# Opening of a two-block transformer kernel: order of the first loads, and where two transposes are done

## The edit

SyncE's queue is put in another order: tile 0 of x, the identity, the first w_in unit, tile 1 of x, the second w_in unit, then the eight row sets that it loads; before, it was the identity, both tiles of x, the row sets and the w_in units. The five row sets that ScalarE loads get a semaphore of their own, and are turned alone into their columns; the turn of all rows comes ahead of chunk 0 tile 1, and its copy after the fourth low part on VectorE. TensorE turns tile 1 of x between the two halves of chunk 0 tile 0 instead of after it. ScalarE casts the second weight unit after squaring tile 1, before it waits for that tile's inverse root, instead of ahead of the squaring. Filling matmuls (`keep_running`): three more ahead of the first turn, and eleven instead of nine ahead of the first chunk.

```diff
@@ -423,13 +423,14 @@
         first_input = {}
 
 
-        def norm_act(act, u, src, xn=xn, sq=sq, dst_stat=0, ready=None, by_row=False):
+        def norm_act(act, u, src, xn=xn, sq=sq, dst_stat=0, ready=None, by_row=False, between=lambda t: None):
 
             for t in range(T):
                 if ready is not None:
                     ready(t)
                 nc.scalar.activation(sq[:, t], src[:, t], ACT.Square,
                                      accum_out=stat[:, dst_stat + t:dst_stat + t + 1]).then_inc(sem(f"ss_{u}"), 1)
+                between(t)
                 act.wait_ge(sem(f"rstd_{u}"), t + 1)
                 to, x_ = xn[:, t], src[:, t]
                 if by_row:
@@ -579,12 +580,16 @@
                                       (high[:, k - k0], low[:, k - k0]), k == 0, k == KD - 1)
             mm.then_inc(full[ring], 1)
 
-        def rounded_linear(pe, u, name, rings, order, ahead_of={}):
+        def rounded_linear(pe, u, name, rings, order, ahead_of={}, between_halves={}):
 
             def x_ready(t, half):
+                if half and (at[0], t) in between_halves:
+                    between_halves[at[0], t]()
                 pe.wait_ge(sem("x_low"), COUNT_FROM[u] + 2 * t + half + 1)
             rest = range(2, parts_of(name)[-1][0] + 1)
+            at = [0]
             for c, t in order + [(c, t) for c in rest for t in range(T)]:
+                at[0] = c
                 if (c, t) in ahead_of:
                     ahead_of[c, t]()
                 rounded_chunk(pe, name, c, t, rings[t], x_ready)
@@ -596,18 +601,24 @@
                                            rowsmall[:, 416:420], rowsmall[:, 420:428])
 
         gain_c = cols[:, P + 2:P + 2 + KD]
+        FIRST_ROWS = 5
+        n_first = COL[ROWS[FIRST_ROWS][0]]
 
         def row_dma(eng, name, r):
             src = A[name]
             axes = "abc"[:len(src.shape)]
             flat = src.rearrange(" ".join(axes) + " -> (" + " ".join(axes) + ")") if len(axes) > 1 else src
-            eng.dma_start(rows_in[COL[name]:COL[name] + r, :], flat.rearrange("(r c) -> r c", c=P)).then_inc(sem("rows_in"), 16)
+            first = COL[name] < COL[ROWS[FIRST_ROWS][0]]
+            eng.dma_start(rows_in[COL[name]:COL[name] + r, :], flat.rearrange("(r c) -> r c", c=P)) \
+                .then_inc(sem("first_rows_in" if first else "rows_in"), 16)
 
         def start_sp(sp):
+            sp.dma_start(X[:, 0], A["x"][0, 0:P]).then_inc(sem("x0_in"), 16)
             sp.dma_start(const[:, 0:P], A["const_table"][:, 0:P]).then_inc(sem("ident_in"), 16)
-            for t in range(T):
-                sp.dma_start(X[:, t], A["x"][0, t * P:(t + 1) * P]).then_inc(sem(f"x{t}_in"), 16)
-            for name, r in ROWS[5:]:
+            stream(sp, [units[0][0]])
+            sp.dma_start(X[:, 1], A["x"][0, P:S]).then_inc(sem("x1_in"), 16)
+            stream(sp, [units[1][0]])
+            for name, r in ROWS[FIRST_ROWS:]:
                 row_dma(sp, name, r)
 
         def second_sp(sp):
@@ -629,7 +640,7 @@
             sp.dma_start(const[:, n_const2:], A["const_table"][:, n_const2:]).then_inc(sem("const2_in"), 16)
 
         def start_act_dma(act):
-            for name, r in ROWS[:5]:
+            for name, r in ROWS[:FIRST_ROWS]:
                 row_dma(act, name, r)
 
         def start_pool(pool):
@@ -640,14 +651,25 @@
 
         def start_pe(pe):
             pe.wait_ge(sem("ident_in"), 16)
-            pe.wait_ge(sem("rows_in"), 16 * len(ROWS))
+            keep_running(pe, 3, width=P)
+            pe.wait_ge(sem("first_rows_in"), 16 * FIRST_ROWS)
+            ps = fill(pe, "D", "first_cols")
+            nc.tensor.transpose(ps[:, 0:n_first], rows_in[0:n_first, :], ident[0:n_first, 0:n_first]).then_inc(full["D"], 1)
+
+        def other_cols_pe(pe):
+            pe.wait_ge(sem("rows_in"), 16 * (len(ROWS) - FIRST_ROWS))
             ps = fill(pe, "D", "cols")
             nc.tensor.transpose(ps[:, 0:NROWS], rows_in[0:NROWS, :], ident[0:NROWS, 0:NROWS]).then_inc(full["D"], 1)
 
         def start_dve(dve):
+            ps = take(dve, "D", "first_cols")
+            nc.vector.tensor_copy(cols[:, 0:n_first], ps[:, 0:n_first]).then_inc(moved["D"], 1)
+            await_moved(dve, "first_cols")
+
+        def other_cols_dve(dve):
             ps = take(dve, "D", "cols")
-            nc.vector.tensor_copy(cols[:, 0:NROWS], ps[:, 0:NROWS]).then_inc(moved["D"], 1)
-            dve.wait_ge(moved["D"], 1)
+            nc.vector.tensor_copy(cols[:, n_first:NROWS], ps[:, n_first:NROWS]).then_inc(moved["D"], 1)
+            await_moved(dve, "cols")
 
         ang = view(11392, 8, 64)
 
@@ -733,9 +755,10 @@
 
         def mixA_pe(pe):
             norm_pe(pe, "a", tiles=(0,))
-            keep_running(pe, 9, width=P)
+            keep_running(pe, 11, width=P)
             rounded_linear(pe, "a", "w_in", "AD", [(0, 0), (0, 1), (1, 0), (1, 1)],
-                           {(0, 1): lambda: norm_pe(pe, "a", tiles=(1,))})
+                           {(0, 1): lambda: other_cols_pe(pe)},
+                           between_halves={(0, 0): lambda: norm_pe(pe, "a", tiles=(1,))})
             if "B" in phases:
                 norm_pe(pe, "m", memx)
 
@@ -871,9 +894,8 @@
             def ready(t):
                 if t:
                     part_high_act(act, "w_in", 0)
-                    part_high_act(act, "w_in", 1)
                 act.wait_ge(sem(f"x{t}_in"), 16)
-            norm_act(act, "a", X, ready=ready)
+            norm_act(act, "a", X, ready=ready, between=lambda t: part_high_act(act, "w_in", 1) if t else None)
             for n in (2, 3):
                 part_high_act(act, "w_in", n)
             for c in range(5):
@@ -985,6 +1007,7 @@
             norm_split_dve(dve, "a", "attn_norm_g", 1)
             part_low_dve(dve, "w_in", 2)
             part_low_dve(dve, "w_in", 3)
+            other_cols_dve(dve)
             rotary_dve(dve)
             for c in range(5):
                 w_ = min(512, IN1 - c * 512)
@@ -3115,7 +3138,7 @@
             cut = unit_at[f"moe.d.{MIDDLE - 1}.{EPQ - 1}"] + 1 if "C" in phases and "O" in phases else 0
 
             few = min(8, cut)
-            stream(sp, names[:few // 2])
+            stream(sp, names[2:few // 2])
             second_sp(sp)
             stream(sp, names[few // 2:few])
             small_sp(sp)
```

## The program it belongs to

```python
h = rms_norm(x, attn_norm_g[l])        # x * rsqrt(mean(x*x) + eps) * gain
proj = h @ w_in[l]                     # [256, 1024] @ [1024, 2496]
c_q, c_kv, k_pe, rq, rk, rv, rg = jnp.split(proj, split_points, axis=-1)
# latent attention on c_q, c_kv, k_pe; chunked retention on rq, rk, rv, rg; w_out and residual
# then cross attention to a memory, a mixture of 32 experts, and a second layer pair with its own mixers
```

## Baseline

| what | before |
|---|---|
| median of 3 runs | 1242.4 us (1242.03 to 1242.45) |
| profiled execution, its own time | 1242.87 us |
| its span in the profile | 1241.1 us |
| TensorE matmul busy | 1135.4 us (91%) |
| VectorE busy | 750.5 us (60%) |
| ScalarE busy | 302.0 us (24%) |
| chain that ended last | PE 77%, DMA 10%, DVE 8%, SPq 2%, ACT 1% |
| granted TensorE clock, mean | 0.976 of full speed |
| moved by DMA | 247.34 MB, mean 199 GB/s |

### One profiled run, no edit

How to read it: one execution, slowest core, us unless ns; L and a number is a source line. 1 busy time by engine, 2 the same in 40 slices (tenths; PEclk the granted TensorE clock), 3 DMA queues, 4 the chain that set the end, 5 groups by cost and what they waited for, 6 DMA issues and landing times.

```text
span 1241.1 us, 20211 instructions
## 1 busy us (share of the span) xinstructions
PE 1135.4 (91%) x8575; PEld 861.6 (69%) x8575; DVE 750.5 (60%) x1209; ACT 302.0 (24%) x515; POOL 96.0 (8%) x88
## 2 busy tenths in 40 slices
PE   6999999999676779999999999899998889999998
PEld 5878847865333334996588888667878775788886
DVE  5678754442120115664788778677856457887785
ACT  5556234310010004333200000425345322000000
POOL 2011000000000000020000000000210541000000
PEclk9999999999897889999999999999899999999999
DMA  9650357189999998543855650334200428655600
GB/s 343 216 204 34 127 198 286 51 338 420 421 419 421 421 421 330 183 144 131 276 181 192 204 189 15 103 136 168 99 2 4 139 64 279 224 173 179 202 1 34
DMA packets 106944, 247.34 MB, mean 199 GB/s; under 512 B 7217, under 2 KB 61632, under 8 KB 94434
## 3 DMA queue, kind: packets, MB, share of 16 engines
q1 hardware_dynamic: 106660, 245.84, 54.3%
q0 software_dynamic: 144, 0.15, 0.1%
q10 hardware_dynamic: 46, 0.01, 0.0%
HBM read 244.93 MB, written 1.05 MB: 198 GB/s over the span
## 4 chain that ended last, share of the span: by engine, by line
PE 77%; DMA 10%; DVE 8%; SPq 2%; issue 2%; ACT 1%; POOL 0%; DVEq 0%
PE bank L502 16%; PE bank L504 16%; PE bank L503 16%; DMA arena<-expert_w_gate 6%; PE bank L360 5%; PE bank L1463 3%; PE bank L1478 2%; SPq L315 2%; PE bank L2605 2%; DMA const<-expert_w_gate 2%; PE bank L2586 1%; DMA arena<-cross_w_q 1%; DVE ring_w_rounded L548 1%; PE bank L2477 1%; PE bank L1916 1%
## 5 line engine op out<-in xcount | busy, mean ns | idle before, releaser
L502 PE MATMUL bank<-work_rounded,work_rounded 128*128 128x512 f32 (+2 forms) x792 | 311.1, 393 | 10.4 <-DVE work_rounded L1850 5.2
L504 PE MATMUL bank<-work_rounded,work_rounded 128*128 128x512 f32 (+2 forms) x792 | 305.4, 386 | 0.0
L503 PE MATMUL bank<-ring_w_rounded,work_rounded 128*128 128x512 f32 (+2 forms) x704 | 271.8, 386 | 0.0
L502 PEld LDWEIGHTS bank<-work_rounded,work_rounded 128*128 128x128 f32 x792 | 148.8, 188 | 40.1 <-issue 8.2
L504 PEld LDWEIGHTS bank<-work_rounded,work_rounded 128*128 128x128 f32 x792 | 148.7, 188 | 28.0
L503 PEld LDWEIGHTS bank<-ring_w_rounded,work_rounded 128*128 128x128 f32 x704 | 132.9, 189 | 23.7 <-issue 0.7
L1357 ACT ACTIVATE arena<-bank 128x256 f32<-128x256 f32 x52 | 20.0, 384 | 413.0 <-PE bank L504 336.6
L1463 PE MATMUL bank<-arena 128*32 128x256 f32 x864 | 69.1, 436 | 45.7 <-DMA arena<-expert_w_gate 29.3
L1850 DVE TENSOR_TENSOR ring_w_rounded<-arena,work_rounded 128x1024 fp32r<-128x1024 f32 x84 | 102.9, 1225 | 2.9
L1849 DVE CAST work_rounded<-arena 128x1024 fp32r<-128x1024 f32 (+1 forms) x140 | 93.8, 670 | 0.3
L1463 PEld LDWEIGHTS bank<-arena 128*32 128x32 f32 x864 | 36.4, 125 | 72.4 <-issue 59.0
(11 more groups left out here) (431 smaller groups left out, 1632.1 us busy)
## 6 DMA issues: line engine op xcount, KB each, us to landing
arena<-expert_w_gate SPq DMA_DIRECT2D x27, 1024.0 KB, 26.1
arena<-expert_w_up SPq DMA_DIRECT2D x27, 1024.0 KB, 23.5
arena<-expert_w_down SPq DMA_DIRECT2D x26, 1024.0 KB, 26.7
arena<-ffn_w_gate SPq DMA_DIRECT2D x22, 1024.0 KB, 5.5
arena<-ffn_w_up SPq DMA_DIRECT2D x22, 1024.0 KB, 8.1
arena<-ffn_w_down SPq DMA_DIRECT2D x22, 1024.0 KB, 5.2
arena<-hy_w_in SPq DMA_DIRECT2D x12, 856.0 KB, 7.1
arena<-w_in SPq DMA_DIRECT2D x8, 1024.0 KB, 13.6
```

The source lines that it names most:

```text
L502: nc.tensor.matmul(out, lhsT[0], rhs[0], start=first, stop=False)
L503: nc.tensor.matmul(out, lhsT[0], rhs[1], start=False, stop=False)
L504: return nc.tensor.matmul(out, lhsT[1], rhs[0], start=False, stop=last)
```

## On the chip

The edit hardly moved the run time (-0.45%).

| what | before | after |
|---|---|---|
| median | 1242.4 us (1241.78 to 1243.03, 5 runs) | 1235.99 us (1234.92 to 1237.09, 5 runs) |
| profiled execution | 1242.87 us, span 1241.1 | 1235.44 us, span 1233.6 |
| TensorE matmul busy | 1135.4 us | 1138.0 us |
| granted TensorE clock, mean | 0.976 | 0.978 |
| chunk 0 tile 1 begins | 23.19 us | 20.72 us |

The ratio is 0.9955, 95% interval [0.9944, 0.9967]: 0.45% faster, where 0.16% was forecast. The opening gave about 2.5 us of the 6.4. The other 4 us came from a place that the change does not touch, 950 us later.

A forecast was written before the change was run, and what follows sets the result against it. The prediction took the first 24 us to be bound by the first weights' load, cast and VectorE's splits, then TensorE. An opening 2.0 us shorter gave 1242.4 - 2.0 = 1240.4 us, range 1238.8 to 1242.2.

The forecast's parts named there:

- The opening: First 24 us: turning tile 1 between halves removes TensorE's 1.63 us wait; chunk 0 tile 1 at 21.2 us, 2.0 sooner.
- Tile 0 and the first rows: In the opening, VectorE's first split waits for tile 0, whose squaring should start about 0.6 us sooner than 5.61 us.
- way to a slower end: Five first row sets compete with bulk loads, land some 4 us late, delay the first turn: 1244.0 us; chance slower 0.06.
- The first weights: In the opening, their load no longer queues behind tile 1 and the rows, so is over some 3 us earlier.
- The fills: Ahead of the first chunk: four more filling instructions cost 0.9 us; TensorE begins that chunk between 13.9 and 15.2 us.
- The gain lasts: Behind the opening: TensorE hardly waits and releases later streams, so the 2.0 us gain lasts to the end.
- the sum: Whole kernel: the opening's gain taken from the time before, 1242.4 - 2.0 = 1240.4 us.

## Afterwards

### Why the prediction was wrong

The main cause of the measured outcome is one stop of TensorE, 3.72 us long near 977 us, that the change removes by luck. TensorE waited there for the next block of its own program, which came only behind a 1 MB weight load; the change moves the places where that program is cut into blocks. Of 6.4 us (1242.4 to 1235.99), about 4 come from there and about 2.5 from the opening.

- **The opening.** The prediction said that the second tile's turn between the halves would take away 1.63 us of waiting on TensorE, and that chunk 0 tile 1 would begin at 21.2 us, 2.0 us sooner (1.1 to 2.6). It began at 20.72 us, 2.47 us sooner. With the turn put back behind the chunk it began at 22.58 us. The mechanism holds, and the size lies within the bounds given.
- **Tile 0 and the first rows.** The squaring of tile 0 began 1.12 us sooner (4.49 for 5.61 us), where 0.6 was said. VectorE's first split gained 0.75 us (9.40 for 10.15): the turn of the first rows waited for their load until 7.95 us, while tile 0 had been scaled by 7.76 us. The prediction's way to a slower end, first rows that land late among bulk loads, so came true in a small form. The first weights, said to be over some 3 us earlier, were so by only 0.68 us: their cast on ScalarE waited for them until 9.70 us, for 10.38 before.
- **The fills.** Four more filling matmuls ahead of the first chunk were said to cost 0.9 us and the first chunk to begin between 13.9 and 15.2 us. The 22 matmuls took 4.39 us, 0.34 us more than the 18 before, and the chunk began at 14.08 us.
- **The gain lasts.** The prediction expected the lead of the opening to last to the end. With all of the change but the shift that it gives to TensorE's program (22 instructions, below), VectorE's instructions came between 1.8 and 2.6 us sooner than before all the way from 30 to 974 us, as was said. In the changed kernel this lead swung between 0.8 and 4.2 us and was 2.68 us just ahead of the stop; with the shift alone it swung between -1.4 and 2.2 us, so the swings belong to the shift.
- **The step that failed** is the sum, 1242.4 - 2.0 = 1240.4 us: it took the rest of the kernel as fixed, with the opening's lead handed on unchanged. But the change also puts 22 instructions more into TensorE's program. That program comes in while it runs, in 16 KB blocks on a DMA queue (70 packets, 1.15 MB). Before, one block came only when a 1 MB weight load had passed, and TensorE stood still for 3.72 us at 977 us; after, the waits in its place are 0.52 and 0.72 us. In the traces of the experiments, as before and after, TensorE went on 2.2 to 2.8 us after the start of the block's packet at each of these waits. With nothing but the shift, made by six idle operations in the kernel before, the time was 1237.64 beside 1241.78 us, 0.30% less [0.16, 0.43]. With all of the change but the shift it was 1239.92 us, 0.15% less [-0.01, 0.32], not clear of noise by itself but near the 2.0 us forecast, and a stop of 3.28 us stood at the same place. The two make 0.45%, the whole of what was measured. With the program cut as before and the weight loads held back, the block's packet started at 975.38 instead of 978.41 us, the wait was 0.71 us, and one of 2.56 us appeared where the loads had gone.
- **What the stop is worth.** After it the granted clock was 0.50, and the 30 matmuls behind it took 1.98 us; with the loads held back the same 30 took 1.10 us, and the next 26 took 0.93 instead of 1.60 us. So the stop cost about 3.0 us of waiting (3.72 - 0.71) and 1.5 us of slow matmuls, some of which later waits absorb.

The Trainium skill, page "Runtime: NRT & Kernel Launch", section "Instruction fetch mechanics", says that an engine's program is streamed in 16 KiB blocks of 256 instructions over a DMA queue that its sequencer drives, and that the cost of crossing a block boundary is "mostly hidden". The traces agree on the blocks (70 packets, 1.15 MB). On the cost the measurement decides: 3.72 us at the boundary that came behind the load.

What is not shown: the moment at which a block is asked for. That it was asked for just behind the load before, and just ahead of it after, is read from where its packet stands among the load's packets and from its earlier start without the load. The kernel before spread from 1238.33 to 1246.29 us in 25 runs on the chip of the experiments, and the change without the shift from 1236.28 to 1243.69 in 10; the changed kernel spread over 2.2 us (5 runs), the shift alone over 2.9 us and the changed kernel with tile 1 turned after the chunk over 3.7 us (10 runs each). A race between block and load that is won in some runs and lost in others may be part of this, but each kernel has one trace, so it is not shown.

### What to carry to other kernels

An idle time of "issue" of some microseconds in a stretch of many small matmuls is a reason to read the instruction queue there: if its block starts just as a large load ends, the load may be what the engine waits for. Then either the load's start or the place where the program is cut can be moved, and a run with each tells. Here a few idle instructions far ahead took off 0.30%, and the change without their shift 0.15%. When an edit adds or removes instructions, a gain or loss of some microseconds far from it can belong to the shift; a run with the shift alone tells.

### What the runs showed of the hardware

- A block of TensorE's program waits behind a weight load that is under way on the DMA engines: before, and with the change unshifted, its packet started as the 1 MB load ended (978.41 and 975.7 us). With no load there it started at 975.38 us in the program of before. It does not wait for all that is queued: with three loads held back together, which ran from 996 to 1005 us, a block started in their midst, at 1001.3 us.
- TensorE ran dry 3.0 us after the last place where one block ends and the next begins (974.05 to 977.04 us) in the stretch of 64x64 matmuls, so a load of 1 MB, which took about 3.5 us here, was long enough to stop it. The other boundaries from 930 to 1000 us cost between 0 and 1.6 us each in the six traces.
- Behind the stops of 3.72, 3.28 and (where the held-back loads ran) 2.56 us the granted clock was 0.50; in the changed kernel, whose waits from 960 to 1000 us were at most 1.31 us, it stayed at 1.00.
- The longest wait of the same sign is another one, which the change leaves as it is: 6.14 us ahead of 371.31 us before, among the loads of expert weights, and 6.0 to 6.3 us in the other five kernels. A block's packet started at 368.46 us, 2.85 us ahead of its end. Whether the block is its cause no run here tests.
